# Moving the low parts of second half-blocks of weights from VectorE to GpSimd in two late layers

## Chip, cores and metric

The kernel runs on one core of a Trainium2 chip, in one launch. The metric is device microseconds of one execution. Before the change the median of three runs is 1469.21 us (1468.68 to 1469.95).

## What is computed

Six transformer-like layers on one sequence of 256 tokens with 1024 features, all in float32. Four layers of a first kind (differential, block-sparse and sliding-window attention, each followed by a squared-ReLU MLP), a norm, and two layers of a second kind. The change touches the second kind alone. Each of these projects the normed stream with one wide matrix, runs three branches on parts of the result, and projects the branches back:

```python
def _layer(x, ...):
    h = _rms_norm(x, norm_g)
    proj = h @ w_in                                  # 1024 x 3104
    (a, a_glu, z_conv, c_q, c_kv, k_rope, z_mla,
     u_sg, v_sg, z_sg) = jnp.split(proj, idx, axis=-1)
    y_conv = _conv_branch(a, a_glu, ...) * silu(z_conv)     # GLU, 31-tap causal conv, layer norm, SiLU, matmul
    y_mla = _mla_branch(c_q, c_kv, k_rope, ...) * silu(z_mla)  # 8 heads from two latents
    y_sg = _sgu_branch(u_sg, v_sg, ...) * silu(z_sg)        # gelu(u) * (masked mixing of layer_norm(gelu(v)))
    y = concatenate([_rms_norm(y_conv, g_conv), _rms_norm(y_mla, g_mla), _rms_norm(y_sg, g_sg)])
    return x + y @ w_out
```

## The kernel before

**Products in parts.** TensorE multiplies numbers of reduced precision (fp32r), so each operand is split into a high part (rounded) and a low part (the rest), and a product is three matmuls: high by high, high by low, low by high (lines 1192 to 1194, and 1616 and 1618 in the MLPs). Activations are split when they leave PSUM. Weights are split in SBUF: ScalarE rounds a block into `whi` (line 710), VectorE subtracts, `wlo = raw - whi` (line 1774). `wlo` lies on the addresses of `raw`.

**Blocks.** Weights come from DRAM in blocks of at most 4096 elements per partition, into three slots used in turn. SyncE issues a block's load once TensorE is through with the block three before it (`block_used`). ScalarE and VectorE split each block by halves, in two steps of their own; `hi_split` and `lo_split` count halves. A second layer has 14 blocks. Numbers 0 to 4, 9 and 10 are parts of `w_in_2` (0, 1, 2, 4 and 9 with 512 columns, 3 with 288, 10 with 256), 5 to 8 the projections of the attention's latents, 11 the convolution's last matrix, 12 and 13 the halves of `w_out_2`. The products of a `w_in_2` block run half by half (`token_major`): 8 units of three matmuls with the first half of the weights, then 8 with the second, each half with a wait of its own. The `w_out_2` blocks (`accumulate`) wait for both halves first.

**Order.** Each engine follows a list of steps written out by hand (`tensor_steps`, `scalar_steps`, `vector_steps`); the only ties between engines are semaphores. TensorE takes blocks 0 and 1 (in layer 0 with 18 keep-busy matmuls, line 1351, after three quarters of block 1), turns the gated product of the convolution (line 1666, waits `glu_ready`), goes on with blocks 2 to 8, turns the convolved features (line 1682), takes block 9, turns the features after SiLU (line 1311, waits `silu_ready`), and goes through block 10, four pairs of heads and, between the second and the third, the mixing matmuls of the spatial gate (line 1697, waits `vln_ready`). Blocks 12 and 13 end the layer. VectorE does the gated product (line 2249), 62 taps of the convolution (lines 2171 and 2174) with splits between them, norms, rope and gates.

**GpSimd** makes constants at launch. In each second layer it loads seven rows of norm parameters (line 2573), makes eight small rope tables from them (line 2580), and later multiplies and adds gain and bias of two layer norms (lines 2584 and 2587): the convolution's, on which ScalarE's SiLU waits, and the spatial gate's, on which the mixing matmuls wait.

Of the kernel before, what the change touches and what calls it, by code (L numbers as in the profile page):

```python
# [7 lines left out]
FP32 = mybir.dt.float32  # L8
# [160 lines left out]
def build(nc, a, out):  # L169
    ctx = ExitStack()  # L170
    with ctx:
# [98 lines left out]
        def risen_to(x, b, part):  # L270
# [6 lines left out]

        pair = [ctx.enter_context(nc.psum_tensor(f"pair{i}", [P, 2, BANK], FP32)) for i in range(4)]

        sem_names = ["raw_loaded0", "raw_loaded1", "raw_loaded2", "hi_split", "lo_split", "block_used",  # L280
                     "filled0", "filled1", "filled2", "filled3", "filled4", "filled5", "filled6", "filled7", "filled8",
                     "filled9",
                     "emptied0", "emptied1", "emptied2", "emptied3", "emptied4", "emptied5", "emptied6", "emptied7", "emptied8",
# [23 lines left out]
        def block_plan():  # L307
# [5 lines left out]
                plan += [(T * w, 1) for _, _, T, w in BLOCKS_2] + [(full, 2), (full, 1)]  # L313
            return plan

        def gain(name, layer, n=KT):

            at = ROW_AT[name] + layer * n
            return lambda kt: colsB[:, at + kt:at + kt + 1]
# [15 lines left out]

        def lanes(ap, shape):
            return ap.to_broadcast(shape)

        def in_blocks(mixer):

            if mixer == "swa":
                return [(0, BANK), (1024, 256), (BANK, BANK)]
            return [(b * BANK, BANK) for b in range(6)]

        def in_columns(b):

# [832 lines left out]
        def _(pe):  # L1179
# [16 lines left out]
            def token_major(p, T, w, k0=0, eighth=None, opening=False, x=(xhi, xlo), vacate=free):  # L1196


                units = [(tt, k) for tt in range(TT) for k in range(T)]
                by_halves = T == KT  # L1200
                if by_halves:
                    units.sort(key=lambda u: u[1] // (KT // 2))
                n = len(units)
                some = range(n) if eighth is None else range(eighth * n // EIGHTHS, (eighth + 1) * n // EIGHTHS)
                s = t.block % SLOTS
                w_hi, w_lo = slot(whi, s, T, w), slot(wlo, s, T, w)
                for u in some:
                    if by_halves and u % (n // 2) == 0:
                        pe.wait_ge(*t["lo_split"].after())
                    if u == 0:  # L1210
                        if not by_halves:
                            pe.wait_ge(*t["lo_split"].after(2))
                        vacate(p)
                    if opening:
                        open_layer(u)
                    tt, k = units[u]
                    tok = slice(tt * P, (tt + 1) * P)
                    m = products(pair[p][:, tt, 0:w], (x[0][:, k0 + k, tok], x[1][:, k0 + k, tok]),
                                 (w_hi[:, k, :], w_lo[:, k, :]), k == 0, k == T - 1)
                    if k == T - 1:  # L1220
                        m.then_inc(*t["block_used"].one())
                if some[-1] == n - 1:
                    t.block += 1
# [45 lines left out]
            def accumulate(x_hi, x_lo, first, last, order, eighth=None, closing=False, operand=None, tiles=range(4), ending=False):  # L1269
# [6 lines left out]
                for u in some:  # L1276
                    n, tt, f = order[u]
                    if order is BY_ENDS and u in ENDS_OPEN:
                        pe.wait_ge(*t["lo_split"].after())
                    if u == 0:  # L1280
                        if order is not BY_ENDS:
                            pe.wait_ge(*t["lo_split"].after(2))
                    if first and u == [i for i, x in enumerate(order) if x[0] == n][0]:
                        free(2 + n)
                    if operand:
                        operand(u)
                    if closing and u == n_units - (4 if order is BY_COLUMNS else 4):
                        turn_stream(0)
                    cols, tok = slice(n * BANK, (n + 1) * BANK), slice(tt * P, (tt + 1) * P)
                    m = products(pair[2 + n][:, tt, :], (x_hi[:, tiles[f], tok], x_lo[:, tiles[f], tok]),  # L1290
                                 (w_hi[:, f, cols], w_lo[:, f, cols]), first and f == 0, last and f == 3)
                    if (tt, f) == (TT - 1, 3):
                        m.then_inc(*t["block_used"].one())
                    elif ending and (n, f) == (1, 3):
                        m.then_inc(*t["last_tile"].one())
# [458 lines left out]
        def _(dve):  # L1754
# [11 lines left out]
            def split(some=(0, 1)):  # L1766
# [2 lines left out]
                    return  # L1769
                s = t.block % SLOTS  # L1770
                for half in some:
                    cols = halves(plan[0][0])[half]
                    dve.wait_ge(*t["hi_split"].after())
                    dve.tensor_tensor(wlo[:, s, cols], raw[:, s, cols], whi[:, s, cols].bitcast(FP32), ALU.subtract)\  # L1774
# [743 lines left out]
        def _(pool):  # L2518
# [44 lines left out]
            pool.wait_ge(sems["block_used"], 2 * sum(len(in_blocks(m)) + 2 + 2 * (FF // BANK) for m in MIXERS[:3]))  # L2563
            pool.dma_start(fing, a["final_norm_g"].partition_broadcast(P)).then_inc(*t["gains_loaded"].one(16))

            for layer in range(DEPTH_2):
                if layer == 0:
                    pool.wait_ge(sems["h_ready"], TT)
# [14 lines left out]
                def gain_and_bias(x, gain_name, bias_name, done):  # L2583
# [2 lines left out]
                    pool.wait_ge(*t["pool_step"].now())  # L2586
                    pool.tensor_tensor(x, x, lanes(param2(bias_name).unsqueeze(1), [P, TT, CW]), ALU.add).then_inc(*done.one())

                pool.wait_ge(sems["emptied4"], conv_centred[layer])
                gain_and_bias(qkv[:, :, 0:CW], "conv_ln_g_2", "conv_ln_b_2", t["ln_ready"])  # L2590
                pool.wait_ge(*t["v_centred"].after())
                gain_and_bias(qkv[:, :, V0:V0 + SGW], "sg_ln_g_2", "sg_ln_b_2", t["vln_ready"])


# [31 lines left out]
```

## Time and profile before

| | |
|---|---|
| runs | 1468.68, 1469.21, 1469.95 us |
| the profiled execution | 1469.95 us, span 1468.2 us |
| TensorE busy | 1428.8 us, 97% of the span |
| VectorE busy | 976.4 us, 67% |
| ScalarE busy | 825.6 us, 56% |
| GpSimd busy | 45.7 us, 3% |
| granted TensorE clock, mean | 0.999 of full speed |

All times in the rows are from the start of the span. The second layers lie at about 1178 to 1468 us. A matmul's duration overlaps with that of the next, so a busy TensorE is read from the waits and from the distance between starts. The number in square brackets at the end of a row is the idle time of the engine before that instruction, with what ended it.

### The profile page before, as it was taken

The page shows a single profiled execution, that of the slowest core. Times are in us where ns is not written, and L with a number is a line of the kernel's source. Part 1 is how long each engine was busy: PE and PEld are TensorE (multiplying, and loading weights), DVE is VectorE, ACT ScalarE, POOL GpSimd, SP SyncE. Part 2 cuts the span into 40 slices and gives each one's busy share as a digit, 9 for nine tenths or more (in the row PEclk, how much of TensorE's full clock was granted, in tenths as well). Part 3 has the DMA queues.
Part 4 walks back from the last instruction along what each step waited for, and adds up shares of the span by engine and source line. Part 5 has one row for each costly group of instructions (what it writes and reads, how often), then busy time and mean ns, then how long its engine had stood idle before and what let it go on. Part 6 is the DMA issues. An engine that isn't in the chain of part 4 may idle for free.

```text
span 1468.2 us, 19149 instructions
## 1 busy us (share of the span) xinstructions
PE 1428.8 (97%) x7754; PEld 1206.9 (82%) x7754; DVE 976.4 (67%) x1412; ACT 825.6 (56%) x1333; POOL 45.7 (3%) x72
## 2 busy tenths in 40 slices
PE   8999999999999999999999999999999999999998
PEld 6877888888778888888888888778888878888887
DVE  6765656556666655675755657667556589878985
ACT  6775435455744443564543446666435368856884
POOL 2100000000000000000000000000000020103010
PEclk9999999999999999999999999999999999999999
DMA  9534545554334544432545555325545554415430
GB/s 296 179 115 144 200 172 200 202 172 152 135 116 177 213 183 174 169 145 101 185 174 187 213 188 172 135 97 184 211 178 182 204 150 157 178 60 187 157 122 30
DMA packets 119524, 242.13 MB, mean 165 GB/s; under 512 B 3098, under 2 KB 48972, under 8 KB 119436
## 3 DMA queue, kind: packets, MB, share of 16 engines
q1 hardware_dynamic: 117664, 237.25, 45.2%
q0 software_dynamic: 1408, 3.52, 1.0%
q8 instruction: 62, 1.02, 0.3%
q14 instruction: 26, 0.21, 0.0%
q10 hardware_dynamic: 364, 0.13, 0.0%
HBM read 239.84 MB, written 1.05 MB: 164 GB/s over the span
## 4 chain that ended last, share of the span: by engine, by line
PE 87%; ACT 7%; DVE 4%; DMA 1%; issue 1%; SPq 0%; DVEq 0%
PE pair L1192 18%; PE pair L1194 18%; PE pair L1193 18%; PE pair L1616 16%; PE pair L1618 8%; PE pair L1377 2%; PE pair L1311 2%; PE pair L1428 2%; DVE wlo L1774 1%; PE pair L1398 1%; ACT whi L710 1%; ACT sm L828 1%; PE pair L1383 1%; ACT xparts L751 1%; DMA raw<-in_w_in 1%
## 5 line engine op out<-in xcount | busy, mean ns | idle before, releaser
L1774 DVE TENSOR_TENSOR wlo<-raw,whi 128x2048 fp32r<-128x2048 f32 (+2 forms) x240 | 505.0, 2133 | 80.1 <-ACT whi L710 76.8
L710 ACT ACTIVATE whi<-raw 128x2048 fp32r<-128x2048 f32 (+2 forms) x238 | 414.6, 1784 | 58.3 <-DMA raw<-in_mlp_w_down 32.0
L1616 PE MATMUL pair<-xparts,whi 128*128 128x512 f32 x1024 | 260.7, 393 | 2.0 <-DVE xparts L1810 1.8
L1192 PE MATMUL pair<-whi,ahi 128*128 128x512 f32 x640 | 253.5, 396 | 1.4 <-DVE alo L1810 1.1
L1193 PE MATMUL pair<-wlo,ahi 128*128 128x512 f32 x640 | 250.0, 391 | 0.0
L1194 PE MATMUL pair<-whi,alo 128*128 128x512 f32 x640 | 249.9, 390 | 0.0
L1192 PE MATMUL pair<-whi,xparts 128*128 128x512 f32 (+2 forms) x608 | 235.7, 388 | 2.5 <-DVE wlo L1774 2.4
L1194 PE MATMUL pair<-whi,xparts 128*128 128x512 f32 (+2 forms) x608 | 229.3, 377 | 0.0
L1193 PE MATMUL pair<-wlo,xparts 128*128 128x512 f32 (+2 forms) x608 | 228.7, 376 | 0.0
L1616 PEld LDWEIGHTS pair<-xparts,whi 128*128 128x128 f32 x1024 | 184.1, 189 | 38.6 <-DVE xparts L1810 4.5
L985 ACT ACTIVATE qkv<-pair 128x512 f32<-128x512 f32 x64 | 38.2, 597 | 269.7 <-PE pair L1618 269.7
L2118 DVE TENSOR_TENSOR qkv<-pair,qkv 128x512 f32<-128x512 f32 x64 | 44.2, 691 | 185.4 <-ACT qkv L985 185.2
L1618 PEld LDWEIGHTS pair<-xparts,wlo 128*128 128x128 f32 x1024 | 141.8, 190 | 11.5
L1618 PE MATMUL pair<-xparts,wlo 128*128 128x256 f32 x1024 | 145.2, 282 | 0.0
L1192 PEld LDWEIGHTS pair<-whi,ahi 128*128 128x128 f32 x640 | 120.7, 189 | 26.3 <-issue 2.2
L1194 PEld LDWEIGHTS pair<-whi,alo 128*128 128x128 f32 x640 | 120.4, 188 | 25.7
L1193 PEld LDWEIGHTS pair<-wlo,ahi 128*128 128x128 f32 x640 | 120.8, 189 | 22.9
L1192 PEld LDWEIGHTS pair<-whi,xparts 128*128 128x128 f32 x608 | 114.4, 188 | 24.1 <-DVE wlo L1774 4.5
L1194 PEld LDWEIGHTS pair<-whi,xparts 128*128 128x128 f32 x608 | 114.3, 188 | 21.4
L1193 PEld LDWEIGHTS pair<-wlo,xparts 128*128 128x128 f32 x608 | 114.6, 188 | 18.6
L751 ACT ACTIVATE xparts<-pair,colsB 128x256 fp32r<-128x256 f32 x96 | 37.7, 478 | 112.4 <-PE pair L1311 112.4
L1810 DVE SCALAR_TENSOR_TENSOR xparts<-pair,colsB,xparts 128x256 fp32r<-128x256 f32 x96 | 39.8, 476 | 57.0 <-ACT xparts L751 57.0
(260 smaller groups left out, 1435.0 us busy)
## 6 DMA issues: line engine op xcount, KB each, us to landing
raw<-in_mlp_w_up SPq DMA_DIRECT2D x32, 2048.0 KB, 8.6
raw<-in_mlp_w_down SPq DMA_DIRECT2D x32, 2048.0 KB, 7.5
raw<-in_diff_w_in SPq DMA_DIRECT2D x20, 1024.0 KB, 7.2
raw<-in_w_in SPq DMA_DIRECT2D x10, 2048.0 KB, 7.9
raw<-in_moba_w_in SPq DMA_DIRECT2D x12, 1024.0 KB, 6.1
raw<-in_diff_w_out SPq DMA_DIRECT2D x4, 2048.0 KB, 7.7
raw<-in_w_uq SPq DMA_DIRECT2D x4, 1152.0 KB, 5.4
raw<-in_moba_w_out SPq DMA_DIRECT2D x2, 2048.0 KB, 7.8
```

The source lines that it names most:

```text
L710: act.activation(whi[:, s, cols], raw[:, s, cols], ACT.Copy).then_inc(*t["hi_split"].one())
L751: act.activation(x_hi[:, kt, :], pair_tile(p, j), ACT.Copy, scale=g).then_inc(*t["xhi_written"].one())
L985: act.activation(rising(part), pair[part][:, :, SEQ:2 * SEQ], ACT.Copy).then_inc(*t["small_copied"].one())
L1192: pe.matmul(dst, x_hi, w_hi, start=first, stop=False)
L1193: pe.matmul(dst, x_hi, w_lo, start=False, stop=False)
L1194: return pe.matmul(dst, x_lo, w_hi, start=False, stop=last)
L1311: m = pe.transpose(pair_tile(p, j)[:, tt * P:(tt + 1) * P], tile(kt)(tt), ident[:, :])
L1616: pe.matmul(pair[f % 2][:, f // 2, :], w_hi[:, k, f * P:(f + 1) * P], xparts[:, k, :, :].rearrange("p a n -> p (a n)"), start=k == 0, stop ...
L1618: m = pe.matmul(pair[f % 2][:, f // 2, 0:SEQ], w_lo[:, k, f * P:(f + 1) * P], xhi[:, k, :], start=False, stop=k == KT - 1)
L1774: dve.tensor_tensor(wlo[:, s, cols], raw[:, s, cols], whi[:, s, cols].bitcast(FP32), ALU.subtract)\
L1810: m = dve.scalar_tensor_tensor(out=x[1][:, kt, :], in0=pair_tile(p, j), scalar=g, in1=x[0][:, kt, :].bitcast(FP32), op0=ALU.mult, op1=ALU. ...
L2118: dve.tensor_tensor(rising(part), pair[part][:, :, 0:SEQ], rising(part), ALU.add)\
```

## The change

In the two second layers the low part of the second half is made by GpSimd, for every block but the first whose weights are spread over eight row tiles, and for the two blocks of `w_out_2`: numbers 1, 2, 3, 4, 9, 10, 12 and 13 of each layer, 16 halves in all. VectorE skips these halves and keeps the first ones. GpSimd waits until ScalarE has rounded the half, subtracts, and counts a semaphore of its own, `pool_split`, for which TensorE waits in place of the second `lo_split`. On GpSimd the halves of blocks 1, 2, 3, 4 and 9 stand after the rope tables and before gain and bias of the convolution's norm, those of blocks 10 and 12 before gain and bias of the gate's norm, that of block 13 after it.

```diff
+        FIRST_BLOCKS = sum(len(in_blocks(m)) + 2 + 2 * (FF // BANK) for m in MIXERS)
+        BLOCKS_LAYER_2 = len(BLOCKS_2) + 2
+        POOL_BLOCKS = [FIRST_BLOCKS + layer * BLOCKS_LAYER_2 + b for layer in range(DEPTH_2)
+                       for b in [b for b, x in enumerate(BLOCKS_2) if b and x[2] == KT] + [len(BLOCKS_2), len(BLOCKS_2) + 1]]
...
@@ token_major (TensorE) @@
                     if by_halves and u % (n // 2) == 0:
-                        pe.wait_ge(*t["lo_split"].after())
+                        if u and t.block in POOL_BLOCKS:
+                            pe.wait_ge(*t["pool_split"].after())
+                        else:
+                            pe.wait_ge(*t["lo_split"].after())
@@ accumulate (TensorE) @@
                     if u == 0:
-                        if order is not BY_ENDS:
+                        if t.block in POOL_BLOCKS:
+                            pe.wait_ge(*t["lo_split"].after())
+                            pe.wait_ge(*t["pool_split"].after())
+                        elif order is not BY_ENDS:
                             pe.wait_ge(*t["lo_split"].after(2))
@@ split (VectorE) @@
                 for half in some:
+                    if half == 1 and t.block in POOL_BLOCKS:
+                        t["hi_split"].n += 1
+                        continue
                     cols = halves(plan[0][0])[half]
@@ GpSimd @@
+            def split_second_half(b):
+                if b not in POOL_BLOCKS:
+                    return
+                s, cols = b % SLOTS, halves(plan[b][0])[1]
+                pool.wait_ge(sems["hi_split"], FIRST_PARTS + 2 * b)
+                pool.tensor_tensor(wlo[:, s, cols], raw[:, s, cols], whi[:, s, cols].bitcast(FP32), ALU.subtract)\
+                    .then_inc(*t["pool_split"].one())
...
+                first = FIRST_BLOCKS + layer * BLOCKS_LAYER_2
+                for b in range(1, 10):
+                    split_second_half(first + b)
                 pool.wait_ge(sems["emptied4"], conv_centred[layer])
                 gain_and_bias(qkv[:, :, 0:CW], "conv_ln_g_2", "conv_ln_b_2", t["ln_ready"])
+                for b in range(10, 13):
+                    split_second_half(first + b)
                 pool.wait_ge(*t["v_centred"].after())
                 gain_and_bias(qkv[:, :, V0:V0 + SGW], "sg_ln_g_2", "sg_ln_b_2", t["vln_ready"])
+                split_second_half(first + 13)
```

GpSimd in a second layer before, from the last load of norm parameters to the gate's norm (`cs2g` are the rope tables, the first pair of `qkv` lines is the convolution's norm, the second the gate's):

```order
L2573 DMA spread<-in_qk_k_g 128x96
L2580 TENSOR_TENSOR cs2g<-cs,spread 128x32 [waits spread_loaded,tables_loaded]
L2580 TENSOR_TENSOR cs2g<-cs,spread 128x32 x7
L2584 TENSOR_TENSOR qkv<-qkv,spread 128x2x256 [waits emptied4]
L2587 TENSOR_TENSOR qkv<-qkv,spread 128x2x256 [waits pool_step]
L2584 TENSOR_TENSOR qkv<-qkv,spread 128x2x256 [waits v_centred]
L2587 TENSOR_TENSOR qkv<-qkv,spread 128x2x256 [waits pool_step]
```

The same place now (line numbers have moved; `wlo` are the low parts):

```order
L2598 DMA spread<-in_qk_k_g 128x96
L2605 TENSOR_TENSOR cs2g<-cs,spread 128x32 [waits spread_loaded,tables_loaded]
L2605 TENSOR_TENSOR cs2g<-cs,spread 128x32 x7
L2588 TENSOR_TENSOR wlo<-raw,whi 128x2048 [waits hi_split] x2
L2588 TENSOR_TENSOR wlo<-raw,whi 128x1152 [waits hi_split]
L2588 TENSOR_TENSOR wlo<-raw,whi 128x2048 [waits hi_split] x2
L2609 TENSOR_TENSOR qkv<-qkv,spread 128x2x256 [waits emptied4]
L2612 TENSOR_TENSOR qkv<-qkv,spread 128x2x256 [waits pool_step]
L2588 TENSOR_TENSOR wlo<-raw,whi 128x1024 [waits hi_split]
L2588 TENSOR_TENSOR wlo<-raw,whi 128x2048 [waits hi_split]
L2609 TENSOR_TENSOR qkv<-qkv,spread 128x2x256 [waits v_centred]
L2612 TENSOR_TENSOR qkv<-qkv,spread 128x2x256 [waits pool_step]
```

Five halves now stand ahead of the convolution's norm and two more ahead of the gate's.

VectorE in layer 0 before, from the second half of block 1 to the taps of the convolution (the first `wlo` is block 1's second half, the next two are block 2, the `qkv` line is the gated product, the `yacc` lines are taps):

```order
L1774 TENSOR_TENSOR wlo<-raw,whi 128x2048 [waits hi_split]
L2240 MEMSET ypad 128x2x30
L1774 TENSOR_TENSOR wlo<-raw,whi 128x2048 [waits hi_split,dve_step]
L1774 TENSOR_TENSOR wlo<-raw,whi 128x2048 [waits hi_split]
L2249 TENSOR_TENSOR qkv<-qkv 128x2x256 [waits sig_ready]
L1774 TENSOR_TENSOR wlo<-raw,whi 128x1152 [waits hi_split] x2
L2171 TENSOR_SCALAR yacc<-ypad,colsA 128x256 [waits emptied0]
L2171 TENSOR_SCALAR yacc<-ypad,colsA 128x256
L2174 SCALAR_TENSOR_TENSOR yacc<-ypad,colsA,yacc 128x256 [waits tap_added] x30
L1774 TENSOR_TENSOR wlo<-raw,whi 128x2048 [waits hi_split]
L2174 SCALAR_TENSOR_TENSOR yacc<-ypad,colsA,yacc 128x256 [waits tap_added] x8
L1774 TENSOR_TENSOR wlo<-raw,whi 128x2048 [waits hi_split]
```

The same place now:

```order
L2254 MEMSET ypad 128x2x30
L1788 TENSOR_TENSOR wlo<-raw,whi 128x2048 [waits hi_split,dve_step]
L2263 TENSOR_TENSOR qkv<-qkv 128x2x256 [waits sig_ready]
L1788 TENSOR_TENSOR wlo<-raw,whi 128x1152 [waits hi_split]
L2185 TENSOR_SCALAR yacc<-ypad,colsA 128x256 [waits emptied0]
L2185 TENSOR_SCALAR yacc<-ypad,colsA 128x256
L2188 SCALAR_TENSOR_TENSOR yacc<-ypad,colsA,yacc 128x256 [waits tap_added] x30
L1788 TENSOR_TENSOR wlo<-raw,whi 128x2048 [waits hi_split]
L2188 SCALAR_TENSOR_TENSOR yacc<-ypad,colsA,yacc 128x256 [waits tap_added] x16
```

The second halves of blocks 1 to 4 are gone from VectorE's list.

## Rows read from the trace of the kernel before

**Rows 1.** Waits of TensorE, 1170 to 1470: us in total, times, longest.

```profile
PE pair L1192 <- DVE wlo L1774: 3.8, 4, 1.6
...
PE pair L1311 <- ACT qkv L1059: 2.2, 2, 1.4
```

**Rows 2.** Busy us by window: window, PE, PEld, DVE, ACT, POOL, clock, DMA.

```profile
1178.00:1318.00 140.00, 131.25 (x769) 114.08 (x768) 120.56 (x246) 104.06 (x191) 12.81 (x19) 1.00 0.41 138
```

**Rows 3.** VectorE by line and shape, 1170 to 1470: total, mean ns, idle.

```profile
L1774 DVE TENSOR_TENSOR wlo<-raw,whi 128x2048 fp32r<-128x2048 f32 x26 | 59.3, 2293 | 5.3 <-ACT whi L710 4.7
L2174 DVE SCALAR_TENSOR_TENSOR yacc<-ypad,colsA,yacc 128x256 f32<-128x256 f32 x120 | 48.2, 476 | 0.0
...
L1774 DVE TENSOR_TENSOR wlo<-raw,whi 128x512 fp32r<-128x512 f32 x8 | 5.3, 689 | 0.1
```

**Rows 4.** GpSimd by line and shape, whole span.

```profile
L2584 POOL TENSOR_TENSOR qkv<-qkv,spread 128x512 f32<-128x512 f32 x4 | 5.2, 1288 | 149.9 <-DVE qkv L2160 149.9
```

**Rows 5.** The rope tables' line: shortest, median and longest ns.

```profile
L2580 POOL TENSOR_TENSOR cs2g<-cs,spread x16: 243/410/2297, 1191.4 to 1339.5; 128x32 f32<-128x32 f32 x16
```

**Rows 6.** Timeline of GpSimd: start, us, instruction, idle before and its releaser.

```profile
1191.35 3.94 POOL L2580 TENSOR_TENSOR cs2g<-cs,spread 128x32 f32<-128x32 f32 x8 [5.49 <-DMA spread<-in_qk_k_g]
1254.67 1.28 POOL L2584 TENSOR_TENSOR qkv<-qkv,spread 128x512 f32<-128x512 f32 x1 [59.37 <-DVE qkv L2160]
1256.03 1.30 POOL L2587 TENSOR_TENSOR qkv<-qkv,spread 128x512 f32<-128x512 f32 x1
...
1331.14 8.65 POOL L2580 TENSOR_TENSOR cs2g<-cs,spread 128x32 f32<-128x32 f32 x8 [6.01 <-DMA spread<-in_qk_k_g]
```

**Rows 7.** Timeline of VectorE.

```profile
1184.36 2.28 DVE L1774 TENSOR_TENSOR wlo<-raw,whi 128x2048 fp32r<-128x2048 f32 x1
...
1250.60 2.29 DVE L1774 TENSOR_TENSOR wlo<-raw,whi 128x2048 fp32r<-128x2048 f32 x1
...
1254.70 1.27 DVE L1818 TENSOR_TENSOR fix<-var,guess 128x8 f32<-128x8 f32 x1
1256.01 0.17 DVE L1819 TENSOR_TENSOR fix<-fix,guess 128x8 f32<-128x8 f32 x1
...
1343.42 11.96 DVE L2174 SCALAR_TENSOR_TENSOR yacc<-ypad,colsA,yacc 128x256 f32<-128x256 f32 x30
...
1377.27 1.27 DVE L1774 TENSOR_TENSOR wlo<-raw,whi 128x512 fp32r<-128x512 f32 x2
```

**Rows 8.** Timeline of TensorE.

```profile
1186.70 0.50 PE L1192 MATMUL pair<-whi,xparts 128*128 128x512 f32 x1 [0.43 <-DVE wlo L1774]
...
1192.86 0.66 PE L1666 MATMUL pair<-ident,qkv 128*128 128x128 f32 x4 [1.16 <-DVE qkv L2249]
...
1261.19 0.66 PE L1311 MATMUL pair<-ident,qkv 128*128 128x128 f32 x4 [1.44 <-ACT qkv L1059]
...
1276.91 1.95 PE L1697 MATMUL pair<-qkv,wsg 128*128 128x64 f32 x16
...
1331.65 0.50 PE L1192 MATMUL pair<-whi,xparts 128*128 128x512 f32 x1 [0.30 <-DVE wlo L1774]
...
1339.95 0.60 PE L1666 MATMUL pair<-ident,qkv 128*128 128x128 f32 x4
...
1379.40 0.39 PE L1192 MATMUL pair<-whi,lhi 128*128 128x512 f32 x1
```

**Rows 9.** Timeline of ScalarE.

```profile
1247.48 1.91 ACT L710 ACTIVATE whi<-raw 128x2048 fp32r<-128x2048 f32 x1
...
1278.07 1.91 ACT L710 ACTIVATE whi<-raw 128x2048 fp32r<-128x2048 f32 x1
```

**Rows 10.** Busy us by window, with the granted TensorE clock before the last two.

```profile
396.00:398.00 2.00, 1.03 (x13) 0.92 (x14) 1.49 (x3) 2.00 (x7) 0.00 (x0) 0.93 0.48 186
398.00:400.00 2.00, 2.00 (x7) 1.59 (x6) 1.45 (x5) 1.24 (x2) 0.00 (x0) 0.50 0.01 4
400.00:402.00 2.00, 2.00 (x8) 1.63 (x7) 1.30 (x7) 1.46 (x8) 0.00 (x0) 0.72 0.00 0
```

More of the change, by code:

```diff
@@ L278, in build @@
         pair = [ctx.enter_context(nc.psum_tensor(f"pair{i}", [P, 2, BANK], FP32)) for i in range(4)]
-        sem_names = ["raw_loaded0", "raw_loaded1", "raw_loaded2", "hi_split", "lo_split", "block_used",
+        sem_names = ["raw_loaded0", "raw_loaded1", "raw_loaded2", "hi_split", "lo_split", "pool_split", "block_used",
                      "filled0", "filled1", "filled2", "filled3", "filled4", "filled5", "filled6", "filled7", "filled8",
@@ L314, in block_plan, with in_blocks @@
             return plan
+        def in_blocks(mixer):
+            if mixer == "swa":
+                return [(0, BANK), (1024, 256), (BANK, BANK)]
+            return [(b * BANK, BANK) for b in range(6)]
+        FIRST_BLOCKS = sum(len(in_blocks(m)) + 2 + 2 * (FF // BANK) for m in MIXERS)
+        BLOCKS_LAYER_2 = len(BLOCKS_2) + 2
+        POOL_BLOCKS = [FIRST_BLOCKS + layer * BLOCKS_LAYER_2 + b for layer in range(DEPTH_2)
+                       for b in [b for b, x in enumerate(BLOCKS_2) if b and x[2] == KT] + [len(BLOCKS_2), len(BLOCKS_2) + 1]]
         def gain(name, layer, n=KT):
@@ L337, in lanes @@
             return ap.to_broadcast(shape)
[L339 to L343, printed above, removed]
         def in_columns(b):
@@ L2564, in _ @@
             pool.dma_start(fing, a["final_norm_g"].partition_broadcast(P)).then_inc(*t["gains_loaded"].one(16))
+            plan = block_plan()
+            def split_second_half(b):
[5 more added lines that the diff above has]
+                    .then_inc(*t["pool_split"].one())
             for layer in range(DEPTH_2):
```

## Prediction

> **What bounds the kernel now.** I read the table of busy shares first: TensorE 97% of the span, VectorE 67%, GpSimd 3%. Then the waits of TensorE over both second layers: 3.8 us for low parts of weights, 2.2 us for the convolution's SiLU on ScalarE, which stands behind a VectorE chain [rows 1]. Then the busy times by stage: in the first of these layers TensorE is busy 131 of 140 us, VectorE 121 [rows 2]. So TensorE sets the end, VectorE runs just ahead of it, and a relief of VectorE can give back a few us at most. What the change can cost has no such cap: TensorE waits for every low part, so what counts is when GpSimd delivers it. For that I read the timelines of GpSimd, VectorE, TensorE and ScalarE around the places where the order changes.
>
> **What moves, and what one piece costs.** In each second layer eight second halves leave VectorE: six of 2048 elements per partition, one of 1152, one of 1024. VectorE is relieved of 2.29 us for a long one [rows 3], some 16 us in a layer. The trace has no such subtraction on GpSimd. Its nearest rows are a product of 128x512 in 1.288 us [rows 4] and products of 128x32, the shortest 0.243 us [rows 5]. The line through both (2.18 ns an element) gives 4.63 us for 2048 elements and 2.7 for 1152. Four times the wide row is 5.15, the upper bound; VectorE's own 2.29 is the lower one. I take 4.63, since the wide row is the nearest in kind and size.
>
> There is a second price. While GpSimd ran its products at 1254.67 and 1256.03 [rows 6], VectorE's product of 128x8 at 1254.70 took 1.27 us; the one at 1256.01 took 0.17 [rows 7]. With both inputs in SBUF the first stood until GpSimd was through. The other way round, GpSimd's 0.243 us product took up to 2.297 [rows 5], as long as a VectorE subtraction. So the two exclude each other, one instruction at a time, and a half on GpSimd may hold up VectorE for 4.63 us where it used VectorE for 2.29. The Trainium skill ("SBUF — State Buffer", Who interferes with whom) states that whoever starts first holds the shared port pair for the whole instruction, if VectorE's has two SBUF inputs. No row here shows it for an instruction of 4.6 us; by that rule the sum below stands, without it rival A's does.
>
> **Step 1: layer 0, block 1.** GpSimd's order is now: seven DMA issues for the norm parameters, the rope tables once these have landed, then the halves. The parameters landed at 1191.35, and the eight table products took 3.94 us beside VectorE subtractions, of which some are gone [rows 6]; at their shortest they take 1.95. So the tables end between 1193.3 and 1195.3; I take 1194.4, and block 1's half is ready at 1194.4 + 4.63 = 1199.0. Before, VectorE made it at 1184.36 + 2.28 [rows 7] and TensorE took it at 1186.70, after a wait of 0.43 us [rows 8]. That is 12.3 us later. 1.16 us come back: TensorE's wait for the gated product at 1192.86 [rows 8] goes, since that product is long done by then. Net 11.1 us; bounds 10.0 (tables 1193.3) and 12.6 (tables 1195.3, half 5.15), and 7.6 if a half takes 2.29 and the tables end early.
>
> VectorE's taps start as much later as TensorE's transposes; the halves of blocks 2 and 3 are done by then or nearly so, and block 4's, which falls among the taps, holds VectorE 4.63 - 2.29 = 2.3 us longer than before. Most of that is covered by the clock's term.
>
> After 12 us of idling I expect the clock to fall. In this trace it fell once: TensorE was busy 1.03 of 2 us, and then the granted clock read 0.50 and 0.72 for 2 us each [rows 10], about 3.1 us at the lower level (1.2 GHz). That costs 1.6 us where matmuls stand back to back. Step 1 with it: 12.7 us.
>
> **Step 2: each layer, the SiLU.** GpSimd's half of block 9 can start when ScalarE has rounded it, 1247.48 + 1.91 = 1249.4 [rows 9]. It ends at 1254.1, or at 1255.2 if it gets in only after VectorE's rope (until 1250.60, [rows 7]). VectorE's small products of the convolution's norm stand behind it. Before, they took 1.75 us from the end of VectorE's own half (1250.60 + 2.29) to the result that let GpSimd start at 1254.67 [rows 6]. Now they end at 1255.2 + 1.6 = 1256.8, or at 1254.1 + 1.2 of rope left + 1.75 = 1257.1: 2.2 to 2.5 us later, although VectorE is rid of its half. From there the chain to TensorE's transposes is closed, and TensorE already waited 1.44 us at 1261.19 [rows 8]. So 2.3 us a layer; -0.5 if nothing is excluded (GpSimd is then through at 1254.1, before 1254.67).
>
> **Step 3: each layer, the spatial gate.** GpSimd's gain and bias of the gate's norm now stand behind the half of block 12. They are needed by the mixing matmuls, which ran at 1276.91 without a wait [rows 8]. ScalarE rounds block 12's second half only after the SiLU gates, until 1278.07 + 1.91 = 1279.98 [rows 9]. Then 4.63 us for the half, 2.66 for gain and bias (1254.67 to 1256.03 + 1.30, [rows 6]) and 0.1 to hand over: 1287.4. TensorE waits 10.5 us. VectorE, whose next work is the mixing's result, waits too, so nothing excludes GpSimd here and nothing is gained meanwhile. Bounds 8.2 (half 2.29) and 11.0 (5.15). Behind it stand the other heads, the scores and the out blocks; VectorE's chain from the mixing to the last scores keeps its length. For the clock I add 0.8, half of the fall's price, since what follows is a chain of short matmuls and waits: 11.3 us a layer. Block 13's half comes later in the queue; VectorE then computes from PSUM, and TensorE takes it about as late as it is ready: nothing.
>
> **Step 4: layer 1, blocks 1 to 3.** Here the parameters land at 1331.14 [rows 6] while TensorE starts block 1 (1331.65). It needs the second half 24 matmuls later, at 0.23 us each (36 fill 1331.65 to 1339.95 [rows 8]): 1337.2. Without exclusion the half would come at 1333.1 + 4.63 = 1337.7: 0.6 us. With it, all that needs two SBUF inputs goes one after another from 1331.6 on, where VectorE's first half of block 1 released TensorE, up to the first tap: tables 2.0, GpSimd's three halves 4.63 + 4.63 + 2.7, VectorE's half of block 2 2.29, the gated product 0.69 (its width in [rows 3]), half of block 3 1.3. That is 1331.6 + 18.2 = 1349.8 against 1343.42 [rows 7]: 6.4 us, whichever goes first. Block 4's half among the taps adds 2.3. VectorE has 0.9 us to spare where block 6 is taken (1377.27 + 1.27 against 1379.40 [rows 7, 8]). So 7.8 us.
>
> **Sum.** 12.7 + 2.3 + 11.3 + 7.8 + 2.3 + 11.3 = 47.7 us. Everything ahead of 1186 us stays as it is, and so does the tail. The profiled execution took 1469.95 us (span 1468.2), 0.74 above the median of the three; with the sum 1517.7, against the median **1517**.
>
> The Trainium skill ("TensorE: Matmul & The Clock Gate", Part 1) states that an idle array goes to half rate and that activity lifts it again. The one fall in the trace, after thin work, agrees. By the page steps 1, 3 and 4 pay a full fall each time, and the sum would be 51; by the rows alone some may pay nothing, and it would be 45.
>
> **Rivals.**
> A. Long instructions don't exclude each other. For it: only short ones are seen doing so. Against it: [rows 5, 7] show full waits and no sharing. Then step 1 gives 10 + 1.6, step 3 11.3 twice, step 2 -0.5 twice, step 4 0.6: 34 us, 1503.
> B. GpSimd subtracts as fast as VectorE, in 2.29 us. Step 1 8 + 1.6, step 3 8.2 + 0.8 twice, step 2 nothing, step 4 about 3: 31 us, 1500. Against it stands the row of 1.288 us for 512 elements, where VectorE takes 0.69 [rows 3, 4].
> C. The clock stays low longer. From the mixing to the last scores TensorE is busy about 11 us in each layer, and at half rate it is no longer ahead of VectorE there. At 3 to 5 us a layer in place of 0.8, and 1.6 more in step 4: about 1525.
> D. The other side: relief decides. If the halves came before TensorE needs them, VectorE's 16 us a layer would pull forward the waits behind it, at most the 3.8 + 2.2 us of [rows 1] and the 1.16 of the gated product: 1462 to 1468. It decides only if block 1's half is ready by 1186.7 and the gate's norm by 1276.9. GpSimd's queue puts the first behind parameters that land at 1191.35 and the second behind a rounding that ends at 1279.98; both would have to come far earlier.
>
> **How the numbers follow.** My sum 0.66, A 0.12, B 0.05, C 0.14, D and whatever else ends at or below 1469 0.03. A measurement of this kernel tells about 0.2% (3 us) from no change. The sum's own range, by the bounds of its terms and with no or full falls of the clock, is 1510 to 1525. To hold 8 in 10 it needs part of A and of C: 1500 to 1530. Faster by over 0.2%: 0.02; within 0.2%: 0.01; slower: 0.97.
>
> **What would show it.** TensorE should stand some 12 us ahead of block 1's second half in layer 0 and some 10 us ahead of the mixing matmuls in both layers, released by GpSimd. GpSimd's 128x2048 should read 4.5 to 5.2 us. Some taps of VectorE, 0.48 us each [rows 3], and some of its small products should read several us. Wrong would be: halves near 2.3 us, taps that keep 0.48 us beside GpSimd, the gate's norm ahead of block 12's half, or waits of TensorE for GpSimd's results that add up to under 25 us.

## The result, and the profile after

The changed kernel takes 1528.8 us (median of four runs, 1527.4 to 1529.4), the kernel before 1469.1 in the same rounds: a ratio of 1.0396, 95% interval [1.0381, 1.0411]. By the ratio that is 58 us more (the two medians lie 59.7 apart), where the forecast had 48 (1517, with 1500 to 1530 as its range). The profiled execution took 1527.4 us, its span is 1525.7. The page gives VectorE 982.0 us busy, 5.6 more than before, though 16 halves of up to 2.29 us were taken from it. The mean granted clock fell from 0.999 to 0.981.

The waits of TensorE after, 1170 to 1530 (us in total, times, longest), to be held against [rows 1]:

```profile
PE pair L1708 <- POOL qkv L2612: 20.2, 2, 10.1
PE pair L1197 <- POOL wlo L2588: 12.4, 2, 12.0
PE pair L1322 <- ACT qkv L1064: 10.7, 2, 5.6
PE pair L1677 <- DVE qkv L2263: 4.1, 1, 4.1
PE pair L1197 <- DVE wlo L1788: 3.6, 4, 1.5
```

L1708 is the mixing, L1197 the products of a weight block, L1322 the transposes after the SiLU, L1677 those of the gated product. All of TensorE's rows of this view sum to 58.3 us, before to 15.6: 42.7 us of new waits.

GpSimd after, answering to [rows 6] (start, us, instruction, idle before and its releaser):

```profile
1191.06 1.72 POOL L2605 TENSOR_TENSOR cs2g<-cs,spread 128x32 f32<-128x32 f32 x8 [6.14 <-DMA spread<-in_qk_k_g]
1192.75 12.72 POOL L2588 TENSOR_TENSOR wlo<-raw,whi 128x2048 fp32r<-128x2048 f32 x3
...
1261.13 4.75 POOL L2588 TENSOR_TENSOR wlo<-raw,whi 128x2048 fp32r<-128x2048 f32 x1 [36.27 <-ACT whi L715]
1268.66 1.29 POOL L2609 TENSOR_TENSOR qkv<-qkv,spread 128x512 f32<-128x512 f32 x1 [2.79 <-DVE qkv L2174]
1270.04 1.30 POOL L2612 TENSOR_TENSOR qkv<-qkv,spread 128x512 f32<-128x512 f32 x1
1271.30 2.35 POOL L2588 TENSOR_TENSOR wlo<-raw,whi 128x1024 fp32r<-128x1024 f32 x1
1297.37 4.50 POOL L2588 TENSOR_TENSOR wlo<-raw,whi 128x2048 fp32r<-128x2048 f32 x1 [23.73 <-ACT whi L715]
1301.83 1.26 POOL L2609 TENSOR_TENSOR qkv<-qkv,spread 128x512 f32<-128x512 f32 x1
```

A long half takes 4.50 us where nothing stands beside it, up to 6.57 where VectorE does (block 2's in layer 1, inside a merged row). The last two rows are step 3 of the prediction: the gate's gain starts when block 12's half is through.

VectorE after, at three places (same columns):

```profile
1260.90 5.33 DVE L1881 TENSOR_TENSOR rope_tmp<-qbuf,cs2g 128x128 f32<-128x128 f32 x4
...
1271.40 2.27 DVE L2214 TENSOR_SCALAR negr<-rstd 128x8 f32<-128x8 f32 x1
...
1369.57 5.01 DVE L2263 TENSOR_TENSOR qkv<-qkv 128x512 f32<-128x512 f32 x1
```

Before, they took 0.89, 0.17 and 0.73 us. In each of them one instruction stands until the GpSimd half beside it is through: one of the four rope products (4.73 us by itself, the half at 1261.13), the negation (the half at 1271.30), and the gated product (block 2's half of 6.57 us, until 1374.1). Where VectorE's busy time went is here: it is booked as busy while it stands.

TensorE after, answering to [rows 8]:

```profile
1197.29 0.79 PE L1197 MATMUL pair<-whi,xparts 128*128 128x512 f32 x1 [11.97 <-POOL wlo L2588]
...
1277.30 1.12 PE L1322 MATMUL pair<-ident,qkv 128*128 128x128 f32 x4 [5.62 <-ACT qkv L1064]
...
1304.48 3.67 PE L1708 MATMUL pair<-qkv,wsg 128*128 128x64 f32 x16 [10.10 <-POOL qkv L2612]
```

The mixing itself takes 3.67 us in place of 1.95: the clock. The windows of 2 us show it (us, busy PE, PEld, DVE, ACT, POOL, granted clock; the last two numbers are of the DMA), first behind the SiLU's wait of layer 0, then at the mixing of layer 0, then behind the SiLU's wait of layer 1:

```profile
1276.00:1278.00 2.00, 0.70 (x4) 0.70 (x4) 1.97 (x8) 1.97 (x4) 0.00 (x0) 0.73 1.01 412
1278.00:1280.00 2.00, 2.00 (x11) 1.92 (x11) 1.45 (x3) 1.99 (x3) 0.00 (x0) 0.50 0.32 131
1280.00:1282.00 2.00, 2.00 (x18) 1.99 (x18) 0.12 (x1) 1.89 (x5) 0.00 (x0) 0.92 0.04 8
...
1304.00:1306.00 2.00, 1.52 (x7) 1.52 (x8) 0.00 (x0) 0.00 (x0) 0.43 (x1) 0.50 0.00 0
...
1448.00:1450.00 2.00, 1.08 (x5) 1.07 (x6) 1.93 (x8) 1.97 (x4) 0.00 (x0) 0.50 1.03 410
1450.00:1452.00 2.00, 2.00 (x12) 1.93 (x11) 1.10 (x1) 1.99 (x4) 0.00 (x0) 0.50 0.37 150
1452.00:1454.00 2.00, 2.00 (x12) 2.00 (x11) 0.00 (x0) 1.50 (x4) 0.00 (x0) 0.50 0.00 0
1454.00:1456.00 2.00, 2.00 (x11) 1.94 (x12) 1.26 (x4) 0.07 (x1) 0.00 (x0) 0.50 0.00 0
1456.00:1458.00 2.00, 2.00 (x12) 2.00 (x12) 1.88 (x5) 2.00 (x9) 0.00 (x0) 0.55 0.00 0
```

The same work after nearly the same wait (5.6 and 5.1 us) runs at half rate (0.50, the lower level of 1.2 GHz) for some 3 us in one layer and 10 in the other (to 1458). There are six falls; before there is none in this stretch. Busy time multiplied by what the clock lacks of 1, summed over the windows from 1180 on, is 16.2 us. With the 42.7 us of waits that makes 58.9, against 57.5 of span.

### The profile page after: what moved, and what is told of

It reads as the page before. It is cut to its first block, busy times and chain, and to the rows that moved or that the text cites. A ratio compares the mean times of both kernels' runs of the same rounds, so it can differ in the third digit from the quotient of the medians.

```text
span 1525.7 us, 19149 instructions
## 1 busy us (share of the span) xinstructions
PE 1443.8 (95%) x7754; PEld 1220.0 (80%) x7754; DVE 982.0 (64%) x1396; ACT 826.2 (54%) x1333; POOL 105.2 (7%) x88
## 4 chain that ended last, share of the span: by engine, by line
PE 82%; DVE 7%; ACT 6%; POOL 2%; DMA 1%; issue 1%; SPq 0%; DVEq 0%; POOLq 0%
PE pair L1197 17%; PE pair L1199 16%; PE pair L1198 16%; PE pair L1627 15%; PE pair L1629 8%; PE pair L1388 2%; DVE wlo L1788 2%; DVE yacc L2188 2%; PE pair L1322 2%; PE pair L1439 2%; PE pair L1409 1%; ACT whi L715 1%; POOL wlo L2588 1%; PE pair L1394 1%; ACT sm L833 1%
## 5 line engine op out<-in xcount | busy, mean ns | idle before, releaser
L1788 DVE TENSOR_TENSOR wlo<-raw,whi 128x2048 fp32r<-128x2048 f32 (+4 forms) x224 | 483.3, 2187 | 87.7 <-ACT whi L715 84.8
L1197 PE MATMUL pair<-whi,ahi 128*128 128x512 f32 x640 | 252.9, 395 | 1.4 <-DVE alo L1824 1.1
L1197 PE MATMUL pair<-whi,xparts 128*128 128x512 f32 (+2 forms) x608 | 238.6, 392 | 14.3 <-POOL wlo L2588 12.4
L1199 PE MATMUL pair<-whi,xparts 128*128 128x512 f32 (+2 forms) x608 | 231.2, 380 | 0.0
L1627 PEld LDWEIGHTS pair<-xparts,whi 128*128 128x128 f32 x1024 | 184.1, 189 | 38.6 <-DVE xparts L1824 4.6
L990 ACT ACTIVATE qkv<-pair 128x512 f32<-128x512 f32 x64 | 38.2, 597 | 266.7 <-PE pair L1629 266.7
L1629 PEld LDWEIGHTS pair<-xparts,wlo 128*128 128x128 f32 x1024 | 141.8, 190 | 11.5
L1197 PEld LDWEIGHTS pair<-whi,xparts 128*128 128x128 f32 x608 | 116.1, 191 | 36.8 <-POOL wlo L2588 13.9
L1197 PEld LDWEIGHTS pair<-whi,ahi 128*128 128x128 f32 x640 | 120.3, 188 | 26.1 <-issue 2.2
L1199 PEld LDWEIGHTS pair<-whi,xparts 128*128 128x128 f32 x608 | 115.9, 191 | 21.8
L2588 POOL TENSOR_TENSOR wlo<-raw,whi 128x2048 fp32r<-128x2048 f32 (+2 forms) x16 | 70.4, 4408 | 205.5 <-ACT whi L715 205.5
```

Of the source, the lines that this page charges most:

```text
L990: act.activation(rising(part), pair[part][:, :, SEQ:2 * SEQ], ACT.Copy).then_inc(*t["small_copied"].one())
L1197: pe.matmul(dst, x_hi, w_hi, start=first, stop=False)
L1199: return pe.matmul(dst, x_lo, w_hi, start=False, stop=last)
L1627: pe.matmul(pair[f % 2][:, f // 2, :], w_hi[:, k, f * P:(f + 1) * P], xparts[:, k, :, :].rearrange("p a n -> p (a n)"), start=k == 0, stop ...
L1629: m = pe.matmul(pair[f % 2][:, f // 2, 0:SEQ], w_lo[:, k, f * P:(f + 1) * P], xhi[:, k, :], start=False, stop=k == KT - 1)
L2588: pool.tensor_tensor(wlo[:, s, cols], raw[:, s, cols], whi[:, s, cols].bitcast(FP32), ALU.subtract)\
```

## Experiments

Each ratio is to the kernel before, run beside it on the same chip; an excess in us is the ratio less 1, times 1469 (the change: 58.2). Its interval is 2 to 3 us to each side (1.2 and 1.3 for blocks 13 and 4 alone, which ran eleven times), so the difference of two excesses is known to some 3 us. The stages come from TensorE's timeline of each profile: how much later than in the kernel before a place was reached, counted from GpSimd's first parameter DMA of layer 0 (us; "gated" is line 1677 of the changed kernel, "norm" the transposes for the convolution's norm, "mix" line 1708).

| kernel | gated 0 | norm 0 | SiLU 0 | mix 0 | gated 1 | norm 1 | SiLU 1 | mix 1 | end |
|---|---|---|---|---|---|---|---|---|---|
| the change | 12.3 | 12.2 | 17.1 | 28.5 | 35.7 | 37.8 | 42.3 | 56.4 | 58.5 |
| only block 12 | 0.0 | 0.0 | -0.6 | 9.7 | 11.2 | 11.2 | 11.3 | 21.6 | 24.2 |
| gate first | 12.1 | 12.0 | 15.9 | 17.5 | 30.1 | 32.2 | 36.7 | 38.3 | 45.7 |
| without 1 | -0.8 | 7.2 | 10.9 | 23.1 | 28.2 | 30.3 | 34.8 | 48.7 | 50.6 |
| without 10 | 12.2 | 12.2 | 14.2 | 28.5 | 35.7 | 38.2 | 40.7 | 52.4 | 54.8 |
| without 9, 10 | 12.2 | 12.2 | 11.7 | 21.9 | 29.1 | 31.2 | 31.4 | 41.7 | 46.7 |
| busy in waits | 12.3 | 12.2 | 16.0 | 26.3 | 34.4 | 36.5 | 41.0 | 51.3 | 51.9 |
| in pieces | 12.8 | 12.7 | 15.3 | 28.5 | 33.4 | 38.6 | 41.7 | 56.1 | 58.1 |
| without 1 to 4 | 0.0 | 0.0 | 4.2 | 16.3 | 18.9 | 18.9 | 23.5 | 37.8 | 40.0 |
| only block 1 | 15.6 | 15.5 | 15.1 | 15.1 | 19.3 | 20.9 | 21.4 | 21.4 | 21.4 |

**Only block 12.** Here and in all "only" and "without" runs the list of blocks is the one edit:

```diff
-                       for b in [b for b, x in enumerate(BLOCKS_2) if b and x[2] == KT] + [len(BLOCKS_2), len(BLOCKS_2) + 1]]
+                       for b in [12]]
```

> One part of the change alone: in each second layer GpSimd takes only the second half of block 12, ahead of the gate's gain and bias as in the changed kernel; the other seven halves are VectorE's again. Theory (step 3: the gate's norm stands behind a half that can start only after ScalarE's rounding, and the terms add): TensorE stands about 10 us before the mixing matmuls in each layer, mixing at half rate costs about 2 us more, 24 to 28 us in all: 1493 to 1497 us. Rival (the terms don't add: the wait for the gate's norm was long because the whole GpSimd queue was late by the halves ahead of it): block 12 alone costs under 6 us: below 1475. Rival (clock is no part of it): 20 us, 1489.

Ratio 1.0176 [1.0161, 1.0191], 25.9 us. The wait is the change's own (its row of the waits):

```profile
PE pair L1708 <- POOL qkv L2612: 20.3, 2, 10.2
```

Step 3 stands by itself: one half at the wrong place in GpSimd's queue is nearly half of the loss. The interval lies above the 20 us that the waits alone would give; both mixings run at half rate.

**The gate's norm first.** All eight halves, one line moved:

```diff
-                for b in range(10, 13):
+                for b in range(10, 12):
                     split_second_half(first + b)
 ...
-                split_second_half(first + 13)
+                for b in range(12, 14):
+                    split_second_half(first + b)
```

> The change with one thing moved: all eight halves stay on GpSimd, but its half of block 12 comes behind the gate's gain and bias. Theory (the place in the queue costs, not the work): TensorE's two waits of 10.1 us for GpSimd before the mixing are gone, with the half-rate clock behind them, 27 to 30 us less than the changed kernel: 1499 to 1502. Rival (the half is only moved to another critical place: VectorE's products of the gate, all inputs in SBUF, now stand beside it, 4.5 us a layer, and the out block's operand comes late): about 20 us less, 1507 to 1511. Rival (the gate's norm is late anyway, behind block 10's half and the convolution's norm): less than 10 us, 1519 or more.

Ratio 1.0312 [1.0295, 1.0329]: 12.4 us less than the change, where the theory had 27 to 30 and even the first rival about 20. The waits before the mixing are gone, as the theory has it (mix 0 at 17.5 in place of 28.5), and 5 us more are lost behind it (gated 1 less mix 0: 12.6, was 7.2). VectorE, then GpSimd, then TensorE of this kernel:

```profile
1296.32 5.05 DVE L2308 TENSOR_TENSOR qkv<-qkv,yacc 128x512 f32<-128x512 f32 x1
```
```profile
1296.29 4.53 POOL L2588 TENSOR_TENSOR wlo<-raw,whi 128x2048 fp32r<-128x2048 f32 x1 [5.48 <-ACT whi L715]
```
```profile
1306.80 0.60 PE L1388 MATMUL pair<-qk_hi 96*128 96x256 f32 x2 [3.94 <-DVE qk_lo L2226]
```

The half now starts 0.03 us ahead of the gate's product (0.69 us in the kernel before), VectorE stands for all of it, and the next head's low parts are late; the clock falls in that wait. The first rival's mechanism holds, and its price is larger than expected: behind the wait the granted clock reads 0.50 from 1308 to 1316.

**Without block 1.**

```diff
+                       for b in [2, 3, 4, 9, 10, 12, 13]]
```

> The change without block 1: its second half goes back to VectorE in both layers, seven halves stay on GpSimd. Theory (steps 1 and 4): in the first of these layers the 12 us wait of TensorE goes, 12.3 us; in the second layer one GpSimd half of 4.5 us less stands ahead of the gated product, 2 to 4.5 us: 14 to 17 us less than the changed kernel, 1512 to 1515. Rival (block 2 or 3 takes over the wait, since the parameters land just as late): 8 us or less, 1520 or more.

Ratio 1.0356 [1.0341, 1.0372], 5.9 us less, where 14 to 17 were expected: the theory missed. The 12 us wait is gone, but 7.2 us are back at the convolution's norm. GpSimd and TensorE of this kernel:

```profile
1207.84 13.93 POOL L2588 TENSOR_TENSOR wlo<-raw,whi 128x2048 fp32r<-128x2048 f32 x1 [5.04 <-ACT whi L715]
```
```profile
1217.41 0.79 PE L1197 MATMUL pair<-whi,xparts 128*128 128x512 f32 x1 [3.57 <-DVE wlo L1788]
```

VectorE's taps come late beside the halves of blocks 2 to 4, and with them a half that VectorE still makes between the taps. In the changed kernel TensorE's own wait had covered that. GpSimd's half of block 4 ended at 1221.8 (1207.84 + 13.93); less the 4.50 us that a half takes alone, it got in at 1217.3, where VectorE passed from that half to the next taps, and one tap (the longest of 46) then took 4.77 us.

**Without blocks 1 to 4.**

```diff
+                       for b in [9, 10, 12, 13]]
```

> The change without blocks 1 to 4: halves of 9, 10, 12 and 13 stay on GpSimd. Theory (steps 1 and 4 in full; without block 1 alone, 5 us of 12 came back in the first layer, since VectorE's taps were as late beside the halves of blocks 2 to 4, and TensorE's wait had only covered it): all 12.2 us of the first layer up to the convolution's norm, and the 7.2 us of the second, of which 5.1 at the gated product, with their half-rate stretches: 18 to 21 us less than the changed kernel, 1508 to 1511. Rival (block 1 alone made what can be had; the rest is the clock's and the later halves'): 8 us or less, 1521 or more.

Ratio 1.0268 [1.0252, 1.0283], 18.8 us less: as expected. Both layers reach "norm" with nothing added by the stretch ahead of it. Steps 1 and 4 are these 19 us; taking block 1 away gave 5.9 only because the others stand behind it.

**Only block 1.**

```diff
+                       for b in [1]]
```

> One part alone: in each second layer GpSimd takes only the second half of block 1, behind the rope tables; the other seven are VectorE's. Theory (step 1: the half waits for the parameters of GpSimd's queue; and the wait of TensorE covers what blocks 2 to 4 do to VectorE, so that block 1 alone costs as much as blocks 1 to 4 do in the first layer): 12.2 us in the first layer, 0.6 to 4 in the second, where the tables and one half stand ahead of the gated product: 13 to 16 us more than before, although the kernel without block 1 alone lost only some 8 of the change's cost. Rival (the terms add): 8 us more than before.

Ratio 1.0121 [1.0106, 1.0136], 17.8 us (this profile, one of the longer runs, 21): a little over the range. The terms don't add: block 1 costs 18 us alone, and the other seven without it cost 6 less than all eight. The wait is even longer than in the change (TensorE):

```profile
1200.78 0.79 PE L1197 MATMUL pair<-whi,xparts 128*128 128x512 f32 x1 [14.63 <-POOL wlo L2588]
```

With the other second halves on VectorE again, the rope tables take 4.04 us beside it (1.72 in the change) and the half 5.60.

**Without block 10.**

```diff
+                       for b in [1, 2, 3, 4, 9, 12, 13]]
```

> The change without block 10: its second half of 1024 elements goes back to VectorE in both layers. In the changed kernel that half (2.35 us, right behind the convolution's gain and bias) stands beside a VectorE negation of 128x8 with one SBUF input that took 2.27 us where it took 0.17 before. Theory (that small instruction stood still for the whole half, and the chain to the SiLU with it): 2.1 us a layer less, 4 to 5 in all: 1524 to 1525. Rival (one SBUF input does not collide; the row is long for another cause): 0 to 1 us, 1528 to 1529, and the negation stays at about 2 us.

Ratio 1.0359 [1.0344, 1.0375], 5.5 us less, within the error of the expected 4 to 5. The negation is back at 0.17 us, and the SiLU comes 2.8 and 1.6 us earlier than in the change. But in layer 0 the mixing is no earlier at all: the clock stays at half rate for 10 us behind the SiLU (windows, as above), where the changed kernel had 3.

```profile
1276.00:1278.00 2.00, 2.00 (x11) 1.92 (x10) 1.99 (x2) 1.99 (x4) 0.00 (x0) 0.50 1.02 422
...
1282.00:1284.00 2.00, 2.00 (x11) 2.00 (x11) 1.93 (x5) 2.00 (x10) 0.00 (x0) 0.50 0.00 0
```

**Without blocks 9 and 10.**

```diff
+                       for b in [1, 2, 3, 4, 12, 13]]
```

> The change without blocks 9 and 10: both halves go back to VectorE in both layers, six halves stay on GpSimd. Theory (step 2, with what the run without block 10 added to it: the rope products stand beside block 9's half, the negation beside block 10's): TensorE's two waits of 5.6 and 5.1 us for the SiLU go back to about 1 us, and the half-rate clock behind them goes, 4.5 to 4.9 us in the first layer and 4.5 to 6.5 in the second: 9 to 12 us less than the changed kernel, 1517 to 1520. Rival (what is gained at the SiLU is lost at the mixing matmuls, which wait for ScalarE's rounding of block 12 at a fixed time after block 1): less than 4 us, 1525 or more.

Ratio 1.0311 [1.0292, 1.0330], 12.5 us less: the theory. The waits for the SiLU are back at 1.8 us in all, below the 2.2 of before:

```profile
PE pair L1322 <- ACT qkv L1064: 1.8, 2, 0.9
```

**Halves in two pieces.**

```diff
+                mid = (cols.start + cols.stop) // 2
+                for part in (slice(cols.start, mid), slice(mid, cols.stop)):
+                    pool.tensor_tensor(wlo[:, s, part], raw[:, s, part], whi[:, s, part].bitcast(FP32), ALU.subtract)\
+                        .then_inc(*t["pool_split"].one())
 ...
-                            pe.wait_ge(*t["pool_split"].after())
+                            pe.wait_ge(*t["pool_split"].after(2))
```

> The change with one size changed: each GpSimd half is done in two instructions of half the length (2 x 1024 elements per partition in place of 2048), everything else as it is. Theory (GpSimd and VectorE exclude each other by the instruction): VectorE gets in between the pieces, so no VectorE instruction stands more than about 2.4 us beside a half: rope products 3 us in place of 5.3, gated product of the second layer 2.8 in place of 5.0, 2 to 8 us less than the changed kernel, 1521 to 1527; GpSimd's pieces last 2.25 to 2.4 us alone, the halves 4.6 to 7 with VectorE between. Rival (GpSimd, or VectorE, keeps hold over several instructions that stand in a row): no change, 1528 to 1530, and rows as long as before. Rival (the halves come later, since VectorE gets in between, and TensorE waits for them): 1530 to 1536.

Ratio 1.0397 [1.0377, 1.0418]: no change in time that these runs can tell, so nothing is seen of the theory's 2 to 8 us. The rows are near what the theory has. GpSimd, then VectorE:

```profile
1260.97 4.96 POOL L2590 TENSOR_TENSOR wlo<-raw,whi 128x1024 fp32r<-128x1024 f32 x2 [35.59 <-ACT whi L715]
```
```profile
1261.17 2.50 DVE L1884 TENSOR_TENSOR qbuf<-rope_tmp 128x128 f32<-128x128 f32 x1
1263.70 2.26 DVE L2169 TENSOR_SCALAR var<-bn 128x2 f32<-128x2 f32 x1
...
1270.39 1.22 DVE L2214 TENSOR_SCALAR negr<-rstd 128x8 f32<-128x8 f32 x1
```

One VectorE instruction stands for each piece, and the negation's time halves with the piece beside it (2.27 to 1.22); the gated product of layer 1 takes 2.73 us, not 5.01. So in these rows they exclude each other by the instruction, whatever its size: a VectorE instruction of 128x2 with one input in SBUF (2.26 us) stood about as long as one of 128x128 with two (2.50). The Trainium skill ("SBUF — State Buffer", Who interferes with whom) states this for two SBUF inputs, and for `tensor_scalar` where it runs in a mode that uses both ports; the rows agree with the blocking, and no run here shows the mode. Why the time stays is shown in part: the first wait grew (13.1 in place of 12.0 us), and what the pieces gain up to the SiLU of layer 0 (15.3 in place of 17.1) and the gated product of layer 1 (33.4 in place of 35.7) is gone again at the next place ("mix 0" 28.5 in both, "norm 1" 38.6 in place of 37.8).

**Busy in the waits.** Extra matmuls before the two waits; the waits for the PSUM buffer that they write now stand ahead of them:

```diff
+                        for q in (5,) + SHARED_WITH[5]:
+                            if t.emptied[q].n:
+                                pe.wait_ge(*t.emptied[q].now())
+                        keep_busy(pair[1][:, 1, :], 40)
                         pe.wait_ge(*t["silu_ready"].after())
 ...
-                        pe.wait_ge(*t["vln_ready"].after())
                         free(5)
+                        keep_busy(pair[1][:, 1, :], 80)
+                        pe.wait_ge(*t["vln_ready"].after())
```

> The changed kernel with nothing moved; TensorE does extra matmuls of 128x256 (bf16) whose result is written over, while it would wait: 40 before the SiLU's transposes (4.3 us of a wait of 5.1 to 5.6) and 80 before the mixing matmuls (8.6 us of 10.1), in both layers. Theory (the granted clock falls in these waits and stays low after them, and that costs): the windows behind the four waits read 1.00 in place of 0.50, 8 to 12 us less than the changed kernel: 1517 to 1521. Rival (the clock is no bound there, VectorE's and ScalarE's chain is): 0 to 3 us, 1526 to 1529, with the clock at 1.00 all the same. Rival (the fall comes anyway, since the extra matmuls are other work than the waits leave out): clock still 0.50, 1529 or more.

Ratio 1.0334 [1.0318, 1.0349], 9.1 us less: in the theory's range (6.6 by the two profiles, of which this one is the longest of its four runs and the change's the shortest). In the first layer the mixing is reached 2.2 us earlier than in the change, and it runs in 2.00 us (TensorE; 3.67 in the change):

```profile
1303.09 2.00 PE L1713 MATMUL pair<-qkv,wsg 128*128 128x64 f32 x16 [1.39 <-POOL qkv L2617]
```

The falls behind the SiLU are gone. Those behind the mixing come later (0.50 at 1306), so the theory's 1.00 behind all four waits did not come, and the windows' sum is 10.4 us. Half-rate matmuls are a price of their own all the same: no half was moved, the SiLU's transposes still come 3.8 and 4.5 us late against "norm" (4.9 and 4.5 in the change), and yet from "SiLU" to "mix" this kernel loses 10.3 us in both layers, as block 12 alone does, where the change loses 11.5 and 14.1.

**Only block 4, and only block 13.**

```diff
+                       for b in [4]]
```

> One part alone: in each second layer GpSimd takes only the second half of block 4, which falls among VectorE's taps of the convolution; the other seven are VectorE's. Theory (a half on GpSimd holds VectorE 4.3 us where it used VectorE for 2.29): VectorE comes 2 us later in each layer out of the taps, and with 0.9 us to spare TensorE waits about 1 us a layer more: 1 to 3 us more than before, with one tap row or the half itself several us long. Rival (the taps' slack covers it): within 1 us of before. Rival (relief decides): 2 us or more less than before.

Ratio 1.0018 [1.0009, 1.0027], 2.6 us more than before: as expected. One tap took 4.86 us.

```diff
+                       for b in [13]]
```

> One part alone, the one that looked free: in each second layer GpSimd takes only the second half of block 13, behind its gate's gain and bias; the other seven are VectorE's again. Theory (GpSimd is done before TensorE needs it, and VectorE has slack there, so a relief of 2.29 us a layer moves nothing): the time of the kernel before, within 1.5 us. Rival (relief decides once the order does no harm): 2 to 4.6 us less than before. Rival (the half stands beside VectorE's small products of the last branch's norm, on the way to the out blocks): 2 to 9 us more than before, with a VectorE row of about 4 us beside it.

Ratio 0.9994 [0.9985, 1.0002]: no change. GpSimd's half (4.62 us) starts at 1303.7, after VectorE's products of two SBUF inputs in that stretch; TensorE never waits for it:

```profile
1303.70 4.62 POOL L2588 TENSOR_TENSOR wlo<-raw,whi 128x2048 fp32r<-128x2048 f32 x1 [27.44 <-ACT whi L715]
```

Of the halves taken alone (1, 4, 12 and 13) it is the one that does no harm, and its relief of 2.29 us a layer buys nothing.

## Why the prediction was right, and where it was not

**The mechanism was right**: TensorE waits for what GpSimd delivers late, and GpSimd and VectorE shut each other out. The new waits are 42.7 us; the steps held 44.5 without the clock. The size was too small: 1528.8 lies above the sum's own range (1510 to 1525), and inside the 1500 to 1530 only because part of rival C had been added to it.

**Step 1** (12.7): 12.2 to 12.3 us. The bound that decided was the landing of the parameters, read rightly; the tables took 1.72 us, nearer their shortest than the 3.1 taken, and a half 4.50. So block 1's second half was used 11.5 us later, not 12.3, and the clock behind the wait took 1.9 in place of 1.6; that the step comes out so near is in part luck. No run moved this half ahead of the tables; that the queue held it is read from GpSimd's rows, where the half starts as the tables end (1191.06 + 1.72). That VectorE's late taps were covered held, but by TensorE's wait and not by the clock's 1.9: the run without block 1 shows 7.2 us of them uncovered.

**Step 2** (2.3 a layer): 4.9 and 4.5. The block 9 part held (2.1 and 2.4 from "norm" to "SiLU" in the run without block 10). What the step left out is block 10's half. It stands right behind the convolution's gain and bias, and I counted only products with two SBUF inputs as exposed; the negation with one stood for all of it.

**Step 3** (11.3 a layer): 13.6 and 16.1. The wait (10.5) came out at 10.1 twice. The mis-sized term is the clock's 0.8. Behind each mixing it was 2.1 (58.5 less 56.4 in layer 1; in layer 0 GpSimd's next parameter load is 30.7 late, the mixing 28.5). And the half rate behind the SiLU cost 1.2 and 3.8 more ahead of the mixing: from "SiLU" to "mix" the change loses 11.5 and 14.1, block 12 alone 10.3 twice, and so does the run that is busy in the waits, where this half rate is gone. Alone, without a long wait for the SiLU, the step costs 24.2 in its profile, near the 22.6 of two terms.

**Step 4** (7.8): 7.2 up to the convolution's norm, 5.1 of it at the gated product, of which 4.1 is one wait for a product of 5.01 us, and the rest behind it, where the clock fell (1.7 by the windows). The step had VectorE's row of instructions right (counted from the layer's first parameter load its taps start 5.8 us late, 6.4 in the step), but the place wrong: TensorE lost the time at the gated product, and was no longer early when VectorE came out of the taps.

**The sum.** 12.2 + 4.9 + 13.6 + 7.2 + 4.5 + 16.1 = 58.5 against 47.7. Of the 10.8 us, 4.8 are step 2's, 7.1 step 3's, and the others -1.1. The clock, for which the terms of steps 1 and 3 held 3.2 us, is 16.2 by the windows. Rival C named the mechanism and the size (1525), but looked for it behind the mixing alone; it is there and behind each SiLU. Rivals A and B fall with the rows of 5.0 us beside GpSimd and 4.50 us for a half. Rival D falls with block 13: there GpSimd is in time, and the relief is worth nothing. Three small sums of the prediction are 0.1 us off (the bounds 7.6 and 8.2 come out at 7.7 and 8.1, and the 2.2 to 2.5 at 2.1 to 2.4); nothing hangs on them.

**The rule on the clock.** By full falls the prediction had 51 us, still 7.5 too few. The Trainium skill ("TensorE: Matmul & The Clock Gate", Part 1) states of a kernel's first matmuls that how many of them run slow differs between runs of the same kernel. The rows here are of waits inside a kernel, and show a like spread: behind the SiLU's wait it was some 3 us of half rate in one layer and 10 in the other, and without block 10 the other way round.

## What to carry over

Moving work to an engine that is idle by its share is paid in three places: in its queue (what stands behind the new instruction, and who waits for that), in the engine relieved (a half of 4.5 us beside VectorE's SBUF work took 4.5 us of VectorE to save 2.29), and in TensorE's clock behind the new waits (16 of 58 us here). Before such a move ask where the relieved engine is waited for at all: here TensorE waited 3.8 us in both layers for low parts, so there was little to win. And read a loss by undoing parts from both sides: one wait hides another, and block 1 was worth 18 us alone and 6 when it was taken out.

## What was not expected of the hardware

- VectorE instructions with one SBUF input and as little as 128x2 elements stood for a whole GpSimd instruction (2.26 and 2.27 us in place of 0.16 and 0.17).
- VectorE's taps, one close behind the other (30 in 11.97 us), did not let GpSimd in: without block 1, a half that it could start at 1207.8 lasted 13.93 us. Reckoned from its end less 4.50 us, it got in where VectorE passed from a half to the next tap, in that run at 1217.3, in the run with block 4 alone at 1210.6, and in the changed kernel at 1220.3.
- The half rate behind one and the same wait lasted some 3 us in one layer and 10 in the other; why, no run here settles. From "SiLU" to "mix" the two layers of one profile differ by 2.6 us through it, in the change and without block 10.
